# A first layer in 512-wide products over two positions, and attention in a pipeline of one stage more

### Which function is being tuned?

```python
def _compress(x, pe, w1, w2):            # CMP_LEN 32, CMP_STRIDE 16, CMP_HIDDEN 256
    idx = np.arange(n_cmp)[:, None] * CMP_STRIDE + np.arange(CMP_LEN)[None, :]
    xb = x[:, idx] + pe[None, None, :, None, :]
    xb = xb.transpose(0, 1, 3, 2, 4).reshape(B, n_cmp, G, CMP_LEN * D)
    return jax.nn.silu(xb @ w1) @ w2
...
    k_cmp = _rms_norm(_compress(_heads(kc, NSA_KV_HEADS), cmp_pe_k[l], cmp_w1_k[l], cmp_w2_k[l]), cmp_k_norm[l])
    v_cmp = _compress(_heads(vc, NSA_KV_HEADS), cmp_pe_v[l], cmp_w1_v[l], cmp_w2_v[l])
...
def _masked_softmax(s, mask):
    s = jnp.where(mask, s, -jnp.inf)
    m = jnp.max(s, axis=-1, keepdims=True)
    m = jnp.where(jnp.isfinite(m), m, 0.0)
    e = jnp.exp(s - m)
    return e / jnp.maximum(jnp.sum(e, axis=-1, keepdims=True), 1e-30)
...
    o = g[..., 0:1] * o_cmp + g[..., 1:2] * o_slc + g[..., 2:3] * o_win
```

### What does the change do?

Two things change in the attention phase, and nothing outside it.

The first layer. Before, a product took as its stationary side 128 columns of the windows, of which 64 belong to the position at hand and 64 to the next (and count for nothing), and 256 columns of weights: 12 products of 256 columns in each unit. Now the 128 columns are two positions that both count, against the 512 columns of weights of both: 6 products of 512 columns in each unit. Of the 128x512 result, the upper left and the lower right 64x256 blocks are kept, copied side by side by partition, and a product with a matrix of two stacked identities (`fold`) sums them and turns them at once. The sigmoid is then worked out on the turned 128x128 tile instead of the 64x256 one, so the old transpose of the result and the padding of the windows go.

The attention items. VectorE now takes the maximum of item i and normalises item i - 1; TensorE turns item i - 2 and takes the values of item i - 3. `probs`, `neg_max` and `row_sum` have three buffers instead of two, the loops run one step longer, and side work that hangs on the values or on the hidden layer is put one to two steps later.

```diff
-        xb_hi, xb_lo = sb("windows_hi", [P, WCOLS + 64], F32R), sb("windows_lo", [P, WCOLS + 64], F32R)
-        pad = sb("windows_pad", [P, 64])
+        xb_hi, xb_lo = sb("windows_hi", [P, WCOLS], F32R), sb("windows_lo", [P, WCOLS], F32R)
-        hid = sb("hidden", [64, 4, CMP_HID])
+        both, fold = sb("hidden_both", [P, CMP_HID]), sb("fold", [P, 64])
+        hid = sb("hidden", [P, 3, P])
-        p, pT = sb("probs", [P, 2, T]), sb("probsT", [P, 2, T])
+        p, pT = sb("probs", [P, 3, T]), sb("probsT", [P, 2, T])
...
-        CMP_AT = {19: 0, 21: 1}
-        OUT_AT = {5: 0, 9: 1, 19: 2, 25: 3}
+        CMP_AT = {20: 0, 22: 1}
+        OUT_AT = {6: 0, 10: 1, 20: 2, 26: 3}
...
+            nc.gpsimd.tensor_tensor(fold[:, :], s.ident[:, 0:64], s.ident[:, 64:P], ALU.add).then_inc(fold_set, 1)
...
-                wh, wl = (x[:, n % HL].rearrange("p (l n) -> p l n", l=4) for x in (s.w_hi, s.w_lo))
-                for e in range(4):
-                    pos = 4 * v + e
-                    c = slice(pos * 64, pos * 64 + P)
-                    mm = three_products(nc, s.mb[1][:, 0:CMP_HID], xb_hi[:, c], xb_lo[:, c], wh[:, e, :], wl[:, e, :],
-                                        pos == 0, pos == CMP_LEN - 1)
+                wh, wl = halves(s, n)
+                for e in range(2):
+                    c = slice((2 * v + e) * P, (2 * v + e + 1) * P)
+                    mm = three_products(nc, s.mb[1][:, :], xb_hi[:, c], xb_lo[:, c], wh[:, e, :], wl[:, e, :],
+                                        (v, e) == (0, 0), (v, e) == (7, 1))
...
                 elif kind == "hidden":
+                    pe.wait_ge(fold_set, 1)
+                    pe.wait_ge(h_kept, 2 * i + 2)
+                    for c in range(2):
+                        mm = nc.tensor.matmul(bank[:, c * 64:(c + 1) * 64], both[:, c * P:(c + 1) * P], fold[:, :], start=True, stop=True)
+                elif kind == "layer2":
                     pe.wait_ge(h_vec, 3 * i + 3)
-                    for c in range(2):
-                        mm = nc.tensor.transpose(bank[:, c * 64:(c + 1) * 64], hid[:, 3, c * P:(c + 1) * P], s.ident[0:64, 0:64])
...
-            for i in range(ITEMS + 2):
+            for i in range(ITEMS + 3):
                 if i < ITEMS:
                     scores(i)
                 for t in AT.get(i, ()):
                     task(t)
-                if 1 <= i <= ITEMS:
-                    turn(i - 1)
-                if i >= 2:
-                    values(i - 2)
+                if 2 <= i <= ITEMS + 1:
+                    turn(i - 2)
+                if i >= 3:
+                    values(i - 3)
...
-                nc.scalar.activation(hid[:, 0, :], s.mb[1][0:64, 0:CMP_HID], ACT.Copy).then_inc(h_exp, 1)
-                act.wait_ge(h_exp, 2 * kv + 1)
-                nc.scalar.activation(hid[:, 1, :], hid[:, 0, :], ACT.Exp, scale=-1.0).then_inc(h_exp, 1)
+                for half in range(2):
+                    rows = slice(half * 64, (half + 1) * 64)
+                    nc.scalar.activation(both[rows, :], s.mb[1][rows, half * CMP_HID:(half + 1) * CMP_HID], ACT.Copy).then_inc(h_kept, 1)
...
-            for i in range(ITEMS + 3):
+            for i in range(ITEMS + 4):
                 if i < ITEMS:
                     exp(i)
-                if 1 <= i <= ITEMS:
-                    copy(i - 1)
+                if 2 <= i <= ITEMS + 1:
+                    copy(i - 2)
...
-            for i in range(ITEMS + 3):
+            for i in range(ITEMS + 4):
                 if i < ITEMS:
                     maximum(i)
-                    normalise(i)
+                if 1 <= i <= ITEMS:
+                    normalise(i - 1)
...
-                if i in (4, 7):
-                    silu(i // 7)
+                if i in (6, 9):
+                    silu(i // 9)
```

More of the change, by code:

```diff
@@ L974, in phase_attention @@
         xb = sb("windows", [P, WCOLS // 2])
-        xb_hi, xb_lo = sb("windows_hi", [P, WCOLS + 64], F32R), sb("windows_lo", [P, WCOLS + 64], F32R)
-        pad = sb("windows_pad", [P, 64])
+        xb_hi, xb_lo = sb("windows_hi", [P, WCOLS], F32R), sb("windows_lo", [P, WCOLS], F32R)
         w2 = sb("w2", [P, 2, 2, HD])
-        hid = sb("hidden", [64, 4, CMP_HID])
+        both, fold = sb("hidden_both", [P, CMP_HID]), sb("fold", [P, 64])
+        hid = sb("hidden", [P, 3, P])
         hidT = sb("hiddenT", [P, 2, 64])
         kn, kst = sb("cmp_keys", [64, 2, HD]), sb("cmp_stats", [64, 4])
-        p, pT = sb("probs", [P, 2, T]), sb("probsT", [P, 2, T])
-        nmax, rsum, rinv = sb("neg_max", [P, 2]), sb("row_sum", [P, 2]), sb("row_inv", [P, 2, 2])
+        p, pT = sb("probs", [P, 3, T]), sb("probsT", [P, 2, T])
+        nmax, rsum, rinv = sb("neg_max", [P, 3]), sb("row_sum", [P, 3]), sb("row_inv", [P, 2, 2])
         aux = sb("fox_aux", [ND, FOX, P], BF16)
@@ L989, in phase_attention @@
         w2_in, xb_first, xb_set, xh, xl = sem("w2_in"), sem("windows_first"), sem("windows_set"), sem("windows_hi"), sem("windows_lo")
-        padded, pad_hi, pad_lo, tabs_in = sem("windows_padded"), sem("windows_pad_hi"), sem("windows_pad_lo"), sem("tabs_in")
-        h_exp, h_vec, k2s, k2v = sem("hid_scalar"), sem("hid_vector"), sem("cmp_out_scalar"), sem("cmp_out_vector")
+        fold_set, tabs_in = sem("fold_set"), sem("tabs_in")
+        h_kept, h_exp, h_vec, k2s, k2v = sem("hid_kept"), sem("hid_scalar"), sem("hid_vector"), sem("cmp_out_scalar"), sem("cmp_out_vector")
         r_a, r_b, roped = sem("rope_a"), sem("rope_b"), sem("roped")
@@ L1060, in _ @@
         def _(pool):
-            nc.gpsimd.memset(pad[:, :], 0.0).then_inc(padded, 1)
+            nc.gpsimd.tensor_tensor(fold[:, :], s.ident[:, 0:64], s.ident[:, 64:P], ALU.add).then_inc(fold_set, 1)
             nc.gpsimd.memset(pcw[:, NSA * 64:], 0.0).then_inc(c_pad, 1)
@@ L1112, in hidden_unit @@
                 if u == 8:
-                    pe.wait_ge(h_exp, 1)
-                pe.wait_ge(xl, 4 * kv + min(v // 2 + v % 2, 3) + 1)
-                wh, wl = (x[:, n % HL].rearrange("p (l n) -> p l n", l=4) for x in (s.w_hi, s.w_lo))
-                for e in range(4):
-                    pos = 4 * v + e
-                    c = slice(pos * 64, pos * 64 + P)
-                    mm = three_products(nc, s.mb[1][:, 0:CMP_HID], xb_hi[:, c], xb_lo[:, c], wh[:, e, :], wl[:, e, :],
-                                        pos == 0, pos == CMP_LEN - 1)
+                    pe.wait_ge(h_kept, 2)
+                pe.wait_ge(xl, 4 * kv + v // 2 + 1)
+                wh, wl = halves(s, n)
[3 more added lines that the diff above has]
+                                        (v, e) == (0, 0), (v, e) == (7, 1))
                 mm.then_inc(s.unit_used, 1)
@@ L1145, in turn @@
                 for b in range(TM):
-                    mm = nc.tensor.transpose(s.gb[2 + i % 2][:, b * P:(b + 1) * P], p[:, i % 2, b * P:(b + 1) * P], s.ident)
+                    mm = nc.tensor.transpose(s.gb[2 + i % 2][:, b * P:(b + 1) * P], p[:, i % 3, b * P:(b + 1) * P], s.ident)
                 mm.then_inc(pt_done, 1)
@@ L1157, in values @@
                 if first and four == 2:
-                    pe.wait_ge(h_exp, 3)
+                    pe.wait_ge(h_kept, 4)
                 out = out_bank(four)[:, (h % 4) * P:(h % 4 + 1) * P]
@@ L1185, in task @@
                 elif kind == "hidden":
+                    pe.wait_ge(fold_set, 1)
[3 more added lines that the diff above has]
+                elif kind == "layer2":
                     pe.wait_ge(h_vec, 3 * i + 3)
-                    for c in range(2):
-                        mm = nc.tensor.transpose(bank[:, c * 64:(c + 1) * 64], hid[:, 3, c * P:(c + 1) * P], s.ident[0:64, 0:64])
-                elif kind == "layer2":
-                    await_task(pe, TASK["hidden", i])
                     pe.wait_ge(w2_in, 16)
@@ L1216, in _ @@
             task(1)
-            pe.wait_ge(pad_hi, 1)
-            pe.wait_ge(pad_lo, 1)
-            for i in range(ITEMS + 2):
+            for i in range(ITEMS + 3):
                 if i < ITEMS:
@@ L1248, in hidden @@
                 if kv:
-                    act.wait_ge(h_vec, 3)
-                nc.scalar.activation(hid[:, 0, :], s.mb[1][0:64, 0:CMP_HID], ACT.Copy).then_inc(h_exp, 1)
-                act.wait_ge(h_exp, 2 * kv + 1)
-                nc.scalar.activation(hid[:, 1, :], hid[:, 0, :], ACT.Exp, scale=-1.0).then_inc(h_exp, 1)
+                    act.wait_ge(turned, TASK["hidden", 0] + 1)
+                for half in range(2):
+                    rows = slice(half * 64, (half + 1) * 64)
+                    nc.scalar.activation(both[rows, :], s.mb[1][rows, half * CMP_HID:(half + 1) * CMP_HID], ACT.Copy).then_inc(h_kept, 1)
             def exp(i):
                 act.wait_ge(max_ready, i + 1)
[L1256 to L1259, removed]
+                if i >= 3:
+                    act.wait_ge(pt_done, i - 2)
+                nc.scalar.activation(p[:, i % 3, :], s.gb[i % 2][:, :], ACT.Exp, bias=nmax[:, i % 3:i % 3 + 1],
```

(23 more changed lines are left out.)

### Where does the old version spend its time?

How to read it: one execution, slowest core, us unless ns; L and a number is a source line. 1 busy time by engine, 2 the same in 40 slices (tenths; PEclk the granted TensorE clock), 3 DMA queues, 4 the chain that set the end, 5 groups by cost and what they waited for, 6 DMA issues and landing times. The chain is left out here.

```text
span 953.7 us, 10777 instructions; the slowest of 8 cores (944.3 to 953.7 us)
## 1 busy us (share of the span) xinstructions
PE 871.4 (91%) x3806; PEld 680.5 (71%) x3816; DVE 787.6 (83%) x1053; ACT 513.3 (54%) x754; POOL 121.0 (13%) x79
## 2 busy tenths in 40 slices
PE   5888999999899999999787868899999999999997
PEld 3666788888687777778576646667677777777775
DVE  6978888888879787988888575788888888889887
ACT  5233322143443333433554656677777777777774
POOL 0000000000000000000693146210111111110000
PEclk9778788999899999999898889999999999999999
DMA  8989999999899999998355464897899999999995
GB/s 265 328 239 337 308 321 289 303 330 306 255 311 311 333 328 320 325 317 306 111 166 182 177 242 158 263 315 256 271 325 335 320 334 323 321 335 322 334 325 202
DMA packets 75174, 272.96 MB, mean 286 GB/s; under 512 B 8390, under 2 KB 9033, under 8 KB 74608
## 3 DMA queue, kind: packets, MB, share of 16 engines
q1 hardware_dynamic: 75024, 272.15, 87.8%
q0 software_dynamic: 96, 0.12, 0.0%
HBM read 271.59 MB, written 0.52 MB: 285 GB/s over the span
## 5 line engine op out<-in xcount | busy, mean ns | idle before, releaser
L333 ACT ACTIVATE w_hi<-w_raw 128x1024 fp32r<-128x1024 f32 x175 | 184.1, 1059 | 218.3 <-DMA w_raw<-in_weights 168.7
L339 DVE TENSOR_TENSOR w_lo<-w_raw,w_hi 128x1024 fp32r<-128x1024 f32 x175 | 225.0, 1298 | 71.3 <-ACT w_hi L333 68.9
L339 DVE TENSOR_TENSOR w_lo<-keys_values,w_hi 128x1024 fp32r<-128x1024 f32 x150 | 191.8, 1294 | 27.5 <-ACT w_hi L333 24.2
L333 ACT ACTIVATE w_hi<-keys_values 128x1024 fp32r<-128x1024 f32 x150 | 158.8, 1061 | 48.6 <-PE product_bank L431 48.4
L429 PE MATMUL product_bank<-w_hi,act_hi 128*128 128x512 f32 x384 | 159.8, 416 | 22.3 <-DVE w_lo L339 11.0
L349 DVE CUSTOM_DVE_ANT_0 w_raw<-w_raw,c_spread 128x1024 f32<-128x1024 f32 x145 | 172.9, 1218 | 6.0 <-DMA w_raw<-in_ada 5.8
L430 PE MATMUL product_bank<-w_lo,act_hi 128*128 128x512 f32 x384 | 157.4, 410 | 0.0
L431 PE MATMUL product_bank<-w_hi,act_lo 128*128 128x512 f32 x384 | 157.3, 410 | 0.0
L429 PE MATMUL product_bank<-w_hi,o_hi 128*128 128x512 f32 x320 | 134.0, 419 | 10.5 <-DVE w_lo L339 5.1
L431 PE MATMUL product_bank<-w_hi,o_lo 128*128 128x512 f32 x320 | 125.5, 392 | 0.0
L430 PE MATMUL product_bank<-w_lo,o_hi 128*128 128x512 f32 x320 | 125.3, 392 | 0.0
(11 more groups left out here) (255 smaller groups left out, 1197.1 us busy)
## 6 DMA issues: line engine op xcount, KB each, us to landing
w_raw<-in_weights SPq DMA_DIRECT2D x175, 512.0 KB, 7.7
keys_values<-in_weights SPq DMA_DIRECT2D x150, 512.0 KB, 11.0
w_raw<-in_ada SPq DMA_DIRECT2D x149, 512.0 KB, 7.3
keys_values<-in_ada SPq DMA_DIRECT2D x12, 512.0 KB, 6.5
front_work<-in_ada SPq DMA_DIRECT2D x9, 512.0 KB, 9.2
keys_values<-in_x SPq DMA_DIRECT2D x3, 1024.0 KB, 11.0
act_slots<-in_ada SPq DMA_DIRECT2D x6, 512.0 KB, 20.3
front_work<-in_x SPq DMA_DIRECT2D x1, 1024.0 KB, 16.4
```

Source lines behind the costliest of these rows:

```text
L333: nc.scalar.activation(s.w_hi[:, n % HL], s.slots[SLOT[i]], ACT.Copy).then_inc(s.w_hi_ready, 1)
L339: nc.vector.tensor_tensor(s.w_lo[:, n % HL], s.slots[SLOT[i]], s.w_hi[:, n % HL].bitcast(F32), ALU.subtract).then_inc(s.w_lo_ready, 1)
```

### How fast was the old version?

| what | before |
|---|---|
| time, median of 3 runs | 949.11 us (948.84 to 949.37) |
| the profiled execution's own time | 955.55 us |
| its span, slowest core | 953.7 us (cores 944.3 to 953.7) |
| mean granted clock of TensorE on that core | 0.943 |
| busy: TensorE, VectorE, ScalarE, GpSimd | 91%, 83%, 54%, 13% |
| HBM, mean over the span | 286 GB/s |

### What did the forecast say?

No engine was taken as full in the attention phase; time for the chain through one item was short. Gains of 5 us (first part), 6 (second) and 1 (products) make 12: 949.1 - 12 = 937 us, range 929 to 945.

### Did it help?

Change in run time: -0.33%.

| what | before | after |
|---|---|---|
| median time | 950.45 us (21 runs) | 948.05 us (21 runs) |
| ratio (of which executions: below) | | 0.9967, 95% interval 0.9953 to 0.9982 |
| span of the profiled execution, slowest core | 953.7 us | 945.9 us |
| attention phase, median of 8 cores | 138.7 us | 134.4 us |
| its first part (with the first layer) | 61.9 us | 57.4 us |

What follows compares the result with a forecast made beforehand.

Steps and rivals of the forecast that it cites:

- 5 us from the attention phase's first part: Attention items beside the first layer: the further stage removes waits; 5 us taken, as VectorE has only 9.6 us idle in 60.
- 6 from its second part: Attention items behind the first layer: the further stage wins back 6 of the 16 us that TensorE idles there.
- 1 from the wide products: First layer: six 512-wide products take 1.38 us a unit against 1.44 for twelve narrow ones; 16 units save about 1 us.
- some 2 us of VectorE: First layer's activation: turning before the sigmoid halves the columns of its three VectorE operations, an estimated 2 us of VectorE.
- The way to the other side: Attention phase: GpSimd and VectorE's splits set the pace, removed waits return, drain grows about 3 us: 952 us; slower 0.06.

### Why was the prediction wrong?

**The main cause.** The prediction was 937 us, a gain of 12 us: 5 us from the attention phase's first part (up to the last product of the first layer), 6 from its second part (from there to the last product with the values) and 1 from the wide products. Measured were 3.1 us of whole time, and 4.3 us of attention phase (138.7 to 134.4): 4.5 in the first part and nothing in the second (75.3 to 75.5). The gain of the second part was eaten by a new wait that came with the other half of the change: the first layer's result is now folded and turned first and activated afterwards, so that between the fold and the second layer, both on TensorE and a step apart, lie a copy and an exponential on ScalarE and three operations on VectorE, where only ScalarE's copy lay before. TensorE stands 7.8 us in two waits before the second layer, with turns and values behind it that it could have done. In the first, 4.8 us, VectorE comes to the activation only behind two low halves of weights; in the second, 3.0 us, VectorE waits 2.2 us for ScalarE's copy, which comes behind two table loads of 1.28 us. With the second-layer products issued one step later, and nothing else changed but the key statistics that follow them, the second part took 69.4 us instead of 75.5 and the phase 128.4: 10.3 us below the kernel before.

**The step that failed** is the term of 6 us for the second part: it came out as nothing (75.3 to 75.5 us). The prediction counted the new order of the activation only as "some 2 us of VectorE" saved, by its work (measured: 5.4 us before, 2.9 after), and put the wait of TensorE for its end at nothing, without a reason. With the first layer's change alone the phase became longer, 140.0 against 138.7 us: 3.9 us less in the first part, 5.2 us more in the second. That lengthening went away, again without the further stage, when the second layer was put a step later (second part 80.5 to 74.4 us). So it was the wait. Whether the later placing alone would shorten the kernel before wasn't tried; TensorE waits 1.4 us for the activation there.

**The second part, 6 us from the further stage: the gain exists, smaller, and was spent.** The stage alone took this part from 75.3 to 72.3 us, half of what was forecast. On top of the first layer's change it took 5.0 us (80.5 to 75.5), and with the later second layer 5.0 us as well (74.4 to 69.4).

**The first part, 5 us: right number, by luck.** It was put down to the stage, and the stage alone gave 1.4 us (61.9 to 60.5). Removing VectorE's wait for the exponential gave little there, since VectorE's next work, the low halves, needs ScalarE's high halves, and ScalarE makes these behind the same exponential. The profile shows the wait move: VectorE's waits for ScalarE's halves of windows and weights are 6.5 and 3.9 us after, and were 1.5 us each before. TensorE's wait for low halves nearly doubled, from 5.5 to 10.3 us. It is the stage that does this: on one core of the kernel with the stage alone VectorE's two waits are 6.5 and 4.5 us and TensorE's is 11.4, and with the first layer's change alone they are 1.5, 1.2 and 5.6. The larger share, 3.9 of the 4.5 us, came with the first layer's change. Some 3.0 us of it are most likely the first activation, which VectorE did in this part (2.98 us there before, none after) and now does in the second; this move wasn't tried alone.

**The wide products, 1 us: small, as forecast, and smaller still.** At full granted clock the pitch is the one that was read ahead, 0.23 us for 512 columns in the first layer too. The prediction left out that part of the first layer runs at the lower clock. From 504.6 to 507.1 us of the kernel before the granted clock is 0.50 (1.2 GHz) and twelve narrow products at 0.21 us take 2.5 us; from 501.6 to 502.9 us of the changed kernel, again at 0.50, the wide ones come every 0.43 us, six of them 2.6 us, so there the width saves nothing. With each product split in two of 256 columns the first part took 57.6 instead of 57.4 us. TensorE waits 10.3 us for low halves in this part, so even the 1 us most likely had no path to the end.

**The way to the other side** that the prediction named, GpSimd and the splits taking the gain back, happened in the first part as far as the splits go. GpSimd's sum of the late modulation did make the 16 normalisings of the NSA items longer (14.1 to 17.6 us), but it didn't take the gain: with the sum cut from 1024 to 8 columns the second part fell by 10.9 us in the kernel before and by 11.0 us in the changed one. What was forecast to stay, stayed: behind the phase both kernels take 357 us.

**What should have been read.** The kernel before already has the pattern in small: TensorE waits 1.4 us there for the activation before it turns it. And after the change TensorE's waits for normalised probabilities, for low halves, for the activation and before the turn of the compressed probabilities are 24.3 us in all, against 25.1 before: a wait that is taken from an engine with an ordered program goes to the next dependence in that program, unless that one has slack too.

### What carries over to other kernels?

When a change reorders a chain across engines (product, activation, transpose, product), count its hops and what each engine's program puts ahead of them, and give the consumer a step of slack for each new hop: here one step more for the second layer was worth 6.1 us, more than the whole change. A further pipeline stage pays only on the path that the waits run through: taking away an engine's wait for X gives little where its next work waits for something made behind X. And a cost that an experiment finds is not a cost of the change until the kernel before has had the same cut.

### What did the runs show of the hardware?

A sum over 128x1024 on GpSimd makes VectorE's instructions beside it longer. Where they overlap, a normalising of 128x512 that takes 0.55 us alone ends just after GpSimd's instruction does. Timeline of the changed kernel, core 1, GpSimd and VectorE:

```profile
567.84 2.35 POOL L371 TENSOR_TENSOR keys_values<-keys_values 128x1024 f32<-128x1024 f32 x1 [0.53 <-ACT keys_values L358]
...
568.49 1.99 DVE L1374 TENSOR_SCALAR probs<-probs,row_inv,gates 128x512 f32<-128x512 f32 x1
...
572.09 2.35 POOL L371 TENSOR_TENSOR keys_values<-keys_values 128x1024 f32<-128x1024 f32 x1 [1.90 <-ACT keys_values L358]
...
572.59 2.13 DVE L1374 TENSOR_SCALAR probs<-probs,row_inv,gates 128x512 f32<-128x512 f32 x1
```

GpSimd ends at 570.19 and 574.44, the normalisings at 570.48 and 574.72 us. It holds for tiny ones as well; this is the slowest core, beside two such sums:

```profile
553.52 4.85 POOL L371 TENSOR_TENSOR keys_values<-keys_values 128x1024 f32<-128x1024 f32 x2
553.58 2.33 DVE L1404 TENSOR_SCALAR cmp_soft<-cmp_soft 128x8 f32<-128x8 f32 x1
...
556.19 2.21 DVE L1409 TENSOR_TENSOR cmp_soft<-cmp_soft,gates 128x8 f32<-128x8 f32 x1
```

Two operations on 128x8 take over 2.2 us each, and the second ends at 558.40 us, just after GpSimd's two sums (558.37). The Trainium skill, in "SBUF — State Buffer", section "Who interferes with whom", says that a VectorE instruction in a two-port mode and GpSimd take a shared pair of ports in turn, each for its whole instruction, and that a VectorE instruction with two inputs from SBUF contends with a GpSimd one that reads SBUF. The trace agrees as far as it goes: the first of the two is a scalar operation, for which the same section of the Trainium skill allows a two-port mode (the trace doesn't name the mode), and the second has two inputs.

Cutting that sum to 8 columns saved 11 us of a 75 us stretch in either kernel. GpSimd was busy only 42% of the stretch, and no other engine is shown to wait for it there: a held VectorE instruction counts as busy. On core 1 of the kernel before, VectorE's busy time in the stretch fell from 48.7 to 37.8 us with the cut.
